# Taking the last output tile's second half ahead of the third row in every normalisation

### Which function is being tuned?

```python
x = layer_norm(ALPHA * x + 0.5 * swiglu(x, w12, w3), ln_g, ln_b)          # 0 and 3
x = layer_norm(ALPHA * x + hybrid_mixer(x, ...), ln_g, ln_b)              # 1
x = layer_norm(ALPHA * x + memory_cross_attention(x, mem, ...), ln_g, ln_b)  # 2

def layer_norm(x, g, b):
    mu = x.mean(-1, keepdims=True)
    var = jnp.square(x - mu).mean(-1, keepdims=True)
    return (x - mu) * lax.rsqrt(var + LN_EPS) * g + b
```

### Which lines change?

`t7` moves ahead of row 2 in both lists. In the list of norms 1 and 2, `s1` also moves from behind row 4 to ahead of it, and `r1` from behind row 5 to ahead of it. VectorE and ScalarE read the same lists; TensorE's order is not touched.

```diff
-LAST_TILE = ["s0", "r0", 0, 1, 2, "t7", 3, "s1", 4, "r1", 5, 6, 7]
-LAST_THREE = ["s0", "r0", "t5", 0, 1, "t6", 2, "t7", 3, 4, "s1", 5, "r1", 6, 7]
+LAST_TILE = ["s0", "r0", 0, 1, "t7", 2, 3, "s1", 4, "r1", 5, 6, 7]
+LAST_THREE = ["s0", "r0", "t5", 0, 1, "t6", "t7", 2, 3, "s1", 4, "r1", 5, 6, 7]
```

### What does the profiler show before the change?

One profiled execution on the slowest core, in us unless ns is written; L12 is line 12 of the kernel. 1 busy time (PEld: TensorE's weight loads), 2 busy tenths in 40 slices (PEclk: granted clock), 3 DMA queues, 4 the chain that ended last, 5 costly groups with the idle time before them and its releaser, 6 DMA issues.

```text
span 3171.8 us, 44800 instructions
## 1 busy us (share of the span) xinstructions
PE 3111.5 (98%) x15968; PEld 2594.6 (82%) x15968; DVE 1479.3 (47%) x2218; ACT 727.5 (23%) x1449; POOL 1735.3 (55%) x987
## 2 busy tenths in 40 slices
PE   8999999999999999999999999999999999999997
PEld 7888875788888979888888888657888888788886
DVE  3332367755546335342243313677565472354323
ACT  1110224422221423110121103234222223231102
POOL 6666552533346745666666675525333567366663
PEclk9999999999999999999999999999999999999998
DMA  4223221211122322223323232212111224122321
GB/s 155 99 95 103 97 94 40 73 61 54 54 80 87 128 73 87 99 93 106 100 88 99 93 107 97 80 47 74 54 54 54 89 91 133 60 92 94 99 100 60
DMA packets 81191, 272.95 MB, mean 86 GB/s; under 512 B 8432, under 2 KB 16912, under 8 KB 81040
## 3 DMA queue, kind: packets, MB, share of 16 engines
q1 hardware_dynamic: 75808, 264.27, 25.2%
q10 hardware_dynamic: 5088, 5.96, 0.6%
q0 software_dynamic: 144, 0.66, 0.1%
HBM read 268.73 MB, written 2.12 MB: 85 GB/s over the span
## 4 chain that ended last, share of the span: by engine, by line
PE 95%; DVE 2%; issue 1%; ACT 1%; DMA 0%; DVEq 0%; ACTq 0%; SPq 0%
PE acc L628 82%; PE aux L628 12%; PE aux L889 1%; DVE xl L1743 0%; ACT xf L1331 0%; DVE xf L1822 0%; ACT xh L1331 0%; DMA xf<-in_xT 0%; DVE ml L1743 0%; PE aux L1259 0%; DVE xf L1825 0%; DVE xf L1768 0%; ACT tmp L1331 0%; ACT L1331 0%; PE aux L1090 0%
## 5 line engine op out<-in xcount | busy, mean ns | idle before, releaser
L599 POOL TENSOR_TENSOR wl<-raw,wh 128x1024 fp32r<-128x1024 f32 x496 | 1213.1, 2447 | 80.1 <-ACT wh L1331 40.0
L602 POOL TENSOR_SCALAR wh<-raw 128x1024 fp32r<-128x1024 f32 x480 | 522.9, 1089 | 1315.8 <-PE acc L628 902.0
L628 PE MATMUL acc<-xh,wh 128*128 128x512 f32 (+1 forms) x2688 | 1016.3, 382 | 17.7 <-ACT xh L1331 14.9
L628 PE MATMUL acc<-xh,wl 128*128 128x512 f32 (+1 forms) x2688 | 987.0, 372 | 0.0
L628 PE MATMUL acc<-xl,wh 128*128 128x512 f32 (+1 forms) x2688 | 948.3, 371 | 0.0
L628 PEld LDWEIGHTS acc<-xh,wh 128*128 128x128 f32 x2688 | 513.2, 191 | 127.0 <-issue 38.6
L628 PEld LDWEIGHTS acc<-xh,wl 128*128 128x128 f32 x2688 | 513.5, 191 | 78.6 <-issue 1.9
L628 PEld LDWEIGHTS acc<-xl,wh 128*128 128x128 f32 x2688 | 488.0, 190 | 87.6
L1743 DVE TENSOR_TENSOR hl<-tmp,hh 128x512 f32 x88 | 238.0, 2705 | 81.9 <-ACT hh L1331 81.9
L628 PE MATMUL acc<-hl,wh 128*128 128x512 f32 (+1 forms) x704 | 264.5, 376 | 0.0
L628 PE MATMUL acc<-hh,wl 128*128 128x512 f32 (+1 forms) x704 | 264.5, 376 | 0.0
(11 more groups left out here) (287 smaller groups left out, 3932.1 us busy)
## 6 DMA issues: line engine op xcount, KB each, us to landing
raw<-in_stream SPq DMA_DIRECT2D x496, 512.0 KB, 3.3
xf<-in_xT SPq DMA_DIRECT2D x2, 1024.0 KB, 10.3
bias<-rel_scratch ACTq DMA_DIRECT2D x2, 1024.0 KB, 6.1
mraw<-in_memT ACTq DMA_DIRECT2D x2, 1024.0 KB, 6.1
out_xT<-xf SPq DMA_DIRECT2D x16, 128.0 KB, 1.7
gate_w<-in_gate_w ACTq DMA_DIRECT2D x2, 512.0 KB, 5.1
const<-in_const POOLq DMA_DIRECT2D x1, 640.0 KB, 6.3
sc<-in_ba_w ACTq DMA_DIRECT2D x2, 256.0 KB, 5.2
```

The costliest lines, as they stand in the source:

```text
L599: pool.tensor_tensor(wl[:, s, :], raw[:, s, :], wh[:, s, :].bitcast(F32), ALU.subtract).then_inc(unit_split, 1)
L602: pool.tensor_scalar(wh[:, s, :], raw[:, s, :], 1.0, 0.0, ALU.mult, ALU.add).then_inc(hi_step, 1)
L628: return pe.matmul(out, w, x, start=start, stop=stop, skip_group_check=True)
```

### How fast was the old version?

| | before |
|---|---|
| median of three runs | 3173.13 us (3171.04 to 3174.22) |
| profiled execution | 3173.57 us, span 3171.8 us |
| TensorE matmuls busy | 3111.5 us (98%) |
| VectorE busy | 1479.3 us (47%) |
| ScalarE busy | 727.5 us (23%) |
| GpSimd busy | 1735.3 us (55%) |
| chain that ended last, by engine | TensorE 95%, VectorE 2%, ScalarE 1%, issue 1% |

### Faster or slower?

About level: a run takes 0.27% more time than it did.

The changed kernel takes 3182.25 us against 3173.41 us before, medians of nine runs each; the ratio is 1.0027, with a 95% interval of 1.0018 to 1.0036. It is slower by 8.8 us, and the profiled spans differ by as much: 3180.7 against 3171.8 us.

What follows compares the result with a forecast made beforehand. TensorE was taken to set the time, holding 95% of the chain that ended last. Losses of 4.4 us (norms 1 and 2), 2.7 (norms 0 and 3) and 0.8 (last norm) sum to 7.9: 3181.5 us, between 3175.5 and 3188.

Steps and rivals of the forecast that it cites:

- That the first wait would go and buy nothing: TensorE's wait for VectorE's last sum (1.7 us in norm 3, layer 0) mostly goes, but later VectorE work is pushed back.
- The schedule's cost in norms 1 and 2: Norms 1 and 2: variance and 1.28 us table load before row 4 cost 1.4 and 0.8 us, 4.4 over two layers.
- the variance comes 1.1 us sooner: Norms 1 and 2: moved ahead of row 4, the second half's variance comes 1.1 us sooner, leaving 1.4 us for norm 1.
- A lower clock after a longer stall can add a little: TensorE's clock may fall after a longer stall and add a little to the 7.9 us; no size given.
- Norms 0 and 3 were forecast to lose 2.7 us: Norms 0 and 3: second half's variance comes 0.5 to 1.4 us later, row 4 follows: three times 0.9, 2.7 us.
- The last norm's 0.8 us: Very last norm: the moved last-tile step waits for TensorE's tile, 0.8 us.

### Why was the prediction right, and where its terms were not?

The prediction was 3181.5 us, slower, and the time is 3182.25 us. The main cause is the one it gave most weight (4.4 of its 7.9 us): in norms 1 and 2 the change puts the second half's variance ahead of row 4, and with it ScalarE's root and 1.28 us table load. TensorE then waits up to 2.3 us for row 4, with 35 matmuls and no longer 16 behind that gate, and these four norms lose 10.0 us. Moving the variance alone made the kernel 3181.80 us; moving the last tile alone left it at 3172.91 us, against 3173.78 before; and the full change with only the table load put behind row 4 took 3174.6 us, which takes back all but 0.8 us, no longer to be told from before (ratio 1.0004, 0.9994 to 1.0014).

- **That the first wait would go and buy nothing** was right. TensorE's waits for the last sum fell from 10.4 to 2.2 us, and the kernel with the last tile's move alone is not measurably faster (ratio 0.9996, 0.9986 to 1.0005). In norm 1 TensorE then waits for ScalarE's rows 2, 4 and 5, and not for the sum.
- **The schedule's cost in norms 1 and 2** was forecast as 1.4 and 0.8 us. Where the clock did not fall behind the gate it measured 1.1 and 0.8 us (the variance moved alone, layer 0). That the variance comes 1.1 us sooner was right too: in norm 1 of layer 0 it begins at 1037.35 and not at 1039.27, and 0.76 us of that is the earlier start of the whole norm, so 1.2 us.
- **"A lower clock after a longer stall can add a little"** was put much too low. In norm 1 of layer 0 of the changed kernel, TensorE stood still for 2.3 us ahead of row 4, and 1.1 us after it began again its matmuls of 256 columns came every 0.21 us and not every 0.12 us: the granted clock was at its lower level, 1.2 GHz and not 2.4, and 0.71 of full speed in the mean of that stretch. The 35 matmuls took 5.95 us and not 4.46: 1.5 us, in each of norms 1 and 2 of both layers, up to 6.0 us of the 10.0 us lost there. With the load behind row 4, the profiled execution shows no fall in norm 1 behind its wait of 1.35 us: 4.63 us for the 35.
- **Norms 0 and 3 were forecast to lose 2.7 us** because the variance would come 0.5 to 1.4 us later; this step failed. It came no later: in norm 3 of layer 0 it starts 15.75 us after the first half of the last output tile, against 15.76. Row 1's subtraction slipped in between two GpSimd operations (0.47 us and not 1.84), and row 2's ended with GpSimd's next one in either order. With the last tile moved in these norms alone the kernel took 3173.26 us, and norm 3's stretch kept its length to 0.01 us. The -1.7 us that the two traces show in these norms is the clock: the kernel with norm 0 as before but the variance moved in norms 1 and 2 shows the same 0.6 and 1.5 us less in norm 0, and 0.8 us more in norm 3 of layer 0, though its order in these norms is that of before.
- **The last norm's 0.8 us** was right: 32.34 us from the first half of its last output tile to the end, against 31.56. VectorE comes to the second half of that tile 0.84 us before TensorE has ended it, and nothing hides that stall.

In norm 2 the change moves the fall and does not bring it. The clock falls there in the kernel before too, behind a wait of 1.1 us, but ahead of that norm's last gate, row 5's high part. The busy times there (length, busy time of each engine, then the granted clock, 0.83, and DMA) and ScalarE's line for that part, in layer 0 before:

```profile
1212.00:1222.00 10.00, 10.00 (x73) 10.00 (x74) 8.02 (x22) 6.62 (x13) 1.66 (x1) 0.83 0.25 93
...
1218.11 0.42 ACT L1331 ACTIVATE xh<-xf 128x256 fp32r<-128x256 f32 x1
```

The part is ready at 1218.53 and TensorE takes it up at 1219.01, so I estimate that the fall cost the kernel before at most 0.5 us in that norm; the clock's share of the 10.0 us is then 5 to 6 us. With the load behind row 4 the clock falls in norm 2 behind a wait of 0.8 us, ahead of row 4 and at no visible cost (the stretch is 176.13 against 176.06 us). So the length of the stall alone does not decide where the clock falls.

So the total came out nearly right in part by luck, with two terms wrong that nearly cancel: norms 0 and 3 were put 4.4 us too high (2.7 us lost in the forecast, 1.7 gained in the traces, by the clock), and norms 1 and 2 were put 5.6 us too low (4.4 against 10.0), again because of the clock.

The Trainium skill's page "ScalarE: Activation LUTs", section "What ACT_TABLE_LOAD costs", gives about 1283 ns for the load and about 1380 ns of drain, 2.66 us per switch. The trace agrees with the load (1.28 us) and shows no drain: the load began 0.02 us after the root ended, and the Tanh 0.01 us after the load.

### What carries over to other kernels?

Before shortening a wait, look for the gate that comes next on the same engine, here a row behind a table load, and count how much work stands behind each: removing a wait ahead of a later gate bought nothing here (3172.91 against 3173.78 us, ratio 0.9986 to 1.0005). When two engines follow one order list, read a move on both: a step that is cheap on VectorE (four operations of 0.16 us each) can carry a 1.3 us load on ScalarE. Place a table load behind the row that the next engine is waiting for; that was worth some 8 us here. And when a gate becomes the last one ahead of a stretch of matmuls, allow for a fall of TensorE's clock in that stretch: the matmuls behind the gate took 1.5 us longer for it in each of the norms 1 and 2 here.

### What was not expected of the hardware?

The clock's fall is worth up to 1.5 us in a norm here, a good part of any gain that such a reordering could bring, and it moves between like norms of unchanged code: norm 0 of layer 1 takes 371.35 us before and 369.88 us in the kernel that leaves it as it was, because the 35 matmuls behind its gate took 5.94 us in one and 4.45 in the other. Where it falls ahead of a gate that is waited for anyhow it costs next to nothing: with the variance moved alone, the wait at the gate in norm 1 is 2.0 us where the clock was high ahead of it and 0.5 us where it was low. What makes the clock fall at one place and not at the other stays open.
